# A chunked recurrence reordered around a Toeplitz matrix with its own memory, and page gathers issued ahead

### What is the reference?

```python
def ssm_mixer(u, s0_re, s0_im, lw):
    ...
    bu_re = jnp.einsum('btgc,gpc->btgp', uf, bb_re)
    bu_im = jnp.einsum('btgc,gpc->btgp', uf, bb_im)
    ...
    pr, pim, xr, xi = lax.associative_scan(_complex_affine_combine, (a_t_re, a_t_im, bu_re, bu_im), axis=1)
    ...
    y = jnp.einsum('btgp,gcp->btgc', xr, c_re) - jnp.einsum('btgp,gcp->btgc', xi, c_im)
    y = y.reshape(bsz, t, SSM_WIDTH) + lw['ssm_d'].astype(f32) * u.astype(f32)
    ...
def attention_sample(...):
    ks_bt = sel_blocks(pad_rows(cat(past_ks, ks_new), SEL_BLOCK))
    vs_bt = sel_blocks(pad_rows(cat(past_vs, vs_new), SEL_BLOCK))
    ...
    o = nsa_block(q, pos, gates, kc, vc, kc_end, ks_bt, vs_bt, kw_all, vw_all, kwpos, n_sel)
```

### What does the change do?

A new order in the recurrence, split transfers, and gathers at other places.

The rotation table is laid out by group and then chunk. The Toeplitz matrix and its rows get memory of their own; zeros are written to the matrix and only its nonzero part is transferred, in two halves of 16 groups. TensorE computes four of the eight transfer-row blocks between the transposes and four after the inputs, does the swap of each part after the inputs of the next, and adds the state product onto the Toeplitz product in PSUM. The loads of the compression weights stand earlier. Stores of the result are split at group 21, the late part standing in the next stage. In sample attention the third pair's first pages are gathered in the prompt attention stage, its other pages by two queues, and the fourth pair's keys and values in separate transfers.

```diff
@@ -91,7 +91,7 @@
-    s.rc, s.rs = (k.mixT[:, 4 * n:4 * n + 4].rearrange("p i t -> p (i t)")[:, 0:64 * GROUPS].rearrange("p (c g) -> p c g", c=64)
+    s.rc, s.rs = (k.mixT[:, 4 * n:4 * n + 4].rearrange("p i t -> p (i t)")[:, 0:64 * GROUPS].rearrange("p (g c) -> p g c", c=64)
@@ -477,12 +477,8 @@
-        hz = rows[0:CH].rearrange("p (g z n) -> p g z n", g=GROUPS, z=2)
-        yu = rows[:, 0:GROUPS * CHUNKS].rearrange("p (g c) -> p g c", c=CHUNKS)
-
-        tz = A.rearrange("p g j c -> p g (j c)")
+        hz = sb("toeplitz_rows", [CH, GROUPS, P])
+        tz = sb("toeplitz", [P, GROUPS, P])
 
         vs = k.cmp[:].rearrange("p a s n -> p (a s n)").rearrange("p (g c) -> p g c", c=CHUNKS)
         z, w = zw[:, 0], zw[:, 1]
...
         @block.sync
         def _(sp):
-            sp.wait_ge(hz_ready, 1)
-            for j in range(8):
-                zeros = (8 - j) * CH
-                sp.dma_start(tz[CH * j:CH * j + CH],
-                             hz.rearrange("c g z n -> c g (z n)")[:, :, zeros:zeros + P]).then_inc(tz_ld, 16)
-            sp.wait_ge(t_free, 5)
-            sp.dma_start(k.cmp_w1[:, 1], k.d["cmp_w1"][:, 1]).then_inc(k.cmp_ld, 16)
+            sp.wait_ge(tr_done, 8)
+            for dst, src in ((k.cmp_w1, k.d["cmp_w1"]), (k.cmp_w2, k.d["cmp_w2"]), (k.cmp_pe, k.d["cmp_pe"])):
+                sp.dma_start(dst, src).then_inc(k.cmp_ld, 16)
+            sp.wait_ge(tz_zero, 1)
+            for half in range(2):
+                at = slice(16 * half, 16 * half + 16)
+                sp.wait_ge(hz_ready, half + 1)
+                for j in range(8):
+                    sp.dma_start(tz[CH * j:CH * j + CH, at, CH * j:P], hz[:, at, 0:P - CH * j]).then_inc(tz_ld[half], 16)
+            sp.wait_ge(t_done, 5)
             sp.dma_start(k.w_glu, k.d["w_glu"]).then_inc(k.glu_ld, 16)
+            sp.wait_ge(y_free, 3)
+            store_y(sp, k, 0, 21, range(8))
             sp.wait_ge(st_ready, 2)
             sp.dma_start(k.o["ssm_state"], st[:]).then_inc(k.stored, 16)
             k.n_stored += 16
-            sp.wait_ge(y_free, 5)
-            for j in range(4):
-                sp.dma_start(y_rows(j), y[CH * j:CH * j + CH]).then_inc(k.y_st, 16)
 
         @block.gpsimd
         def _(pool):
-            pool.memset(hz[:, :, 0, :], 0.0).then_inc(hz_zero, 1)
-
+            pool.memset(tz[:], 0.0).then_inc(tz_zero, 1)
+
+            def direct_term(half):
+
+                at = slice(16 * half, 16 * half + 16)
+                nc.gpsimd.tensor_tensor(hz[:, at, 0:CH], hz[:, at, 0:CH], dI[:, at], ALU.add).then_inc(hz_ready, 1)
+
+            pool.wait_ge(d_ready, 1)
+            pool.wait_ge(h_free, 4)
+            direct_term(0)
...
+                    if n == 4:
+                        pool.wait_ge(h_free_late, 4)
+                        direct_term(1)
...
         def _(act):
-                nc.scalar.activation(ms_[:, 4 * i:4 * i + 4, :], ps[:, i % 3, :].rearrange("p (g n) -> p g n", g=4),
+                nc.scalar.activation(ms_[:, 4 * i:4 * i + 4, :], ps[:, 5 + i % 3, :].rearrange("p (g n) -> p g n", g=4),
...
-            for i in range(8):
-                act.wait_ge(h_done, i + 1)
-                nc.scalar.activation(hz[:, 4 * i:4 * i + 4, 1, :], ps[0:CH, 3 + i % 3, :].rearrange("p (g n) -> p g n", g=4),
-                                     ACT.Copy).then_inc(h_free, 1)
-            for q, (g0, g1) in enumerate(VCH):
+            def input_copy(q):
+                g0, g1 = VCH[q]
                 act.wait_ge(v_done, q + 1)
                 nc.scalar.activation(vs[:, g0:g1, :], ps[:, q, 0:(g1 - g0) * CHUNKS].rearrange("p (g c) -> p g c", c=CHUNKS),
                                      ACT.Copy).then_inc(v_free, 1)
+
+            def transfer_copy(i):
+            for q in range(5):
+                input_copy(q)
+            for i in range(4, 8):
+                transfer_copy(i)
+
+            act.wait_ge(st_ready, 1)
             for q, (g0, g1) in enumerate(VCH):
-                act.wait_ge(t_done, q + 1)
-                nc.scalar.activation(yu[:, g0:g1, :], ps[:, q, 0:(g1 - g0) * CHUNKS].rearrange("p (g c) -> p g c", c=CHUNKS),
-                                     ACT.Copy).then_inc(t_free, 1)
-
-            act.wait_ge(t_free, 5)
-            for dst, src in ((k.cmp_w1[:, 0], k.d["cmp_w1"][:, 0]), (k.cmp_w2, k.d["cmp_w2"]), (k.cmp_pe, k.d["cmp_pe"])):
-                act.dma_start(dst, src).then_inc(k.cmp_ld, 16)
-            act.wait_ge(y_free, 5)
-            for j in range(4, 8):
-                act.dma_start(y_rows(j), y[CH * j:CH * j + CH]).then_inc(k.y_st, 16)
+                act.wait_ge(y_done, q + 1)
+                nc.scalar.activation(y[:, g0:g1, :], ps[:, q, 0:(g1 - g0) * CHUNKS].rearrange("p (g c) -> p g c", c=CHUNKS),
+                                     ACT.Copy).then_inc(y_free, 1)
...
+            tt(dI, k.ident[0:CH, 0:CH].unsqueeze(1).to_broadcast([CH, GROUPS, CH]),
+               dT[:].unsqueeze(2).to_broadcast([CH, GROUPS, CH]), ALU.mult).then_inc(d_ready, 1)
+            for i in range(4):
+                dve.wait_ge(h_done, i + 1)
+                nc.vector.tensor_copy(hz[:, 4 * i:4 * i + 4], ps[0:CH, i, :].rearrange("p (g n) -> p g n", g=4)).then_inc(h_free, 1)
+            mg = bc4[:].rearrange("p a g c -> p (a g c)").rearrange("p (g c) -> p g c", c=64)
+            v(nc.vector.tensor_copy(mg, m8[:].unsqueeze(2).to_broadcast([P, GROUPS, 64])))
+            v(nc.vector.memset(mg[:, :, 0:1], 0.0))
                 dve.wait_ge(v_free, q + 1)
-                v.go(tt(z[:, g0:g1, :], vs[:, g0:g1, 0:64], gc(rc, g0, g1), ALU.mult))
+                v.go(tt(z[:, g0:g1, :], vs[:, g0:g1, 0:64], rc[:, g0:g1], ALU.mult))
                 dve.wait_ge(sw_done, q + 1)
...
-            mg = bc4[:].rearrange("p a g c -> p (a g c)").rearrange("p (g c) -> p g c", c=64)
-            v(nc.vector.tensor_copy(mg, m8[:].unsqueeze(2).to_broadcast([P, GROUPS, 64])))
-            v(nc.vector.memset(mg[:, :, 0:1], 0.0))
             nc.vector.tensor_tensor_scan(w.rearrange("p g c -> p (g c)"), mg.rearrange("p g c -> p (g c)"),
...
@@ -598,21 +612,12 @@
...
-                if q in (2, 3, 4):
-                    add(q - 2)
-
-            add(3)
-            add(4)
         @block.tensor
         def _(pe):
...
+                pe.wait_ge(tz_ld[0], 128)
+                if g1 > 16:
+                    pe.wait_ge(tz_ld[1], 128)
+                for g in range(g0, g1):
+                    mm = nc.tensor.matmul(ps[:, q, CHUNKS * (g - g0):CHUNKS * (g - g0 + 1)], tz[:, g, :], k.U[:, g, :],
+                                          start=(g == g0), stop=False, skip_group_check=True)
+                mm.then_inc(t_done, 1)
+
+            def output(q):
+                g0, g1 = VCH[q]
+                pe.wait_ge(ss_ready, q + 1)
+                for g in range(g0, g1):
+                    mm = nc.tensor.matmul(ps[:, q, CHUNKS * (g - g0):CHUNKS * (g - g0 + 1)],
+                                          cp[:, g, 1:9, :].rearrange("p l c -> p (l c)"), ss[:, g, :], start=False,
+                                          stop=(g == g1 - 1), skip_group_check=True)
+                mm.then_inc(y_done, 1)
+
+            def turned(i):
+
                 if i >= 3:
                     pe.wait_ge(tr_free, i - 2)
                 for g in range(4 * i, 4 * i + 4):
...
+
+            for i in range(8):
+                turned(i)
+                if i % 2:
+                    transfer(i // 2)
+            pe.wait_ge(k.u_loaded, 128)
+            inputs(0)
+            for q in range(1, 5):
+                inputs(q)
+                swapped(q - 1)
+            swapped(4)
+            for i in range(4, 8):
+                transfer(i)
+            pe.wait_ge(h_free_late, 4)
+            pe.wait_ge(v_free, 5)
+            toeplitz(0)
+            toeplitz(1)
+            for q in range(3):
+                turned_back(q)
+            toeplitz(2)
+            turned_back(3)
+            toeplitz(3)
+            turned_back(4)
+            toeplitz(4)
+            for q in range(5):
+                output(q)
+
+
+def store_y(eng, k, g0, g1, steps):
+
+    y = k.cmp[:].rearrange("p a s n -> p (a s n)").rearrange("p (g c) -> p g c", c=CHUNKS)
+    for j in steps:
+        eng.dma_start(k.d["y_scr"][CH * g0:CH * g1, j, :].rearrange("(g c) n -> c g n", c=CH),
+                      y[CH * j:CH * j + CH, g0:g1]).then_inc(k.y_st, 16)
+
+
+def gather_pages(eng, dst, pool, pages, first, loaded, groups=4, lo=0, hi=256):
 
     with eng.Fori(0, groups) as i:
         at = [eng.value_load(pages[0:1, bass.ds(4 * i + (first + n), 1)], min_val=0, max_val=POOL - 1) for n in range(4)]
         for n in range(4):
-            eng.dma_start(dst[:, bass.ds(4 * i + n, 1), :].rearrange("p o f -> p (o f)"),
-                          pool[bass.ds(at[n], 1)].rearrange("o p f -> (o p) f")).then_inc(loaded, 16)
+            eng.dma_start(dst[:, bass.ds(4 * i + n, 1), lo:hi].rearrange("p o f -> p (o f)"),
```

(147 more changed lines are left out.)

13 lines of the change are left out of this document (4 added, 9 removed).

### What does the profiler show before the change?

The page is one execution under the profiler, slowest core; times in us unless marked ns, Lnnn a source line. Parts: engine busy times, 40 slices in busy tenths (PEclk is TensorE's granted clock), DMA queues, the critical chain, the costliest instruction groups (busy, mean ns, idle before and its releaser), DMA issues. The chain is left out here.

```text
span 2356.0 us, 36614 instructions
## 1 busy us (share of the span) xinstructions
PE 2159.2 (92%) x11561; PEld 1894.3 (80%) x11561; DVE 1667.9 (71%) x3771; ACT 837.3 (36%) x1565; POOL 738.0 (31%) x651
## 2 busy tenths in 40 slices
PE   7986998876799999996999899999999999999989
PEld 5555887543599889996888788998899999999978
DVE  6556122656465368998999677887998989898853
ACT  2130122552332223344887333332332333333331
POOL 0520221203133355552444222223433333333303
PEclk9997799778899999997999899999999999999999
DMA  5206433505223234334666777888887878787711
GB/s 214 26 29 133 147 108 116 178 1 176 100 79 92 87 129 155 132 134 179 195 195 185 289 296 296 307 305 316 297 304 282 305 281 309 278 311 278 271 58 41
DMA packets 194282, 448.24 MB, mean 190 GB/s; under 512 B 26433, under 2 KB 109635, under 8 KB 184643
## 3 DMA queue, kind: packets, MB, share of 16 engines
q1 hardware_dynamic: 137314, 222.02, 28.7%
q0 software_dynamic: 44288, 156.92, 19.6%
q10 hardware_dynamic: 12576, 67.97, 7.3%
HBM read 394.07 MB, written 54.80 MB: 191 GB/s over the span
## 5 line engine op out<-in xcount | busy, mean ns | idle before, releaser
L2788 PE MATMUL e_ps<-w_hi,v_hi 128*128 128x448 f32 x512 | 190.2, 372 | 11.8 <-DVE w_lo L2656 7.1
L2477 ACT ACTIVATE v_hi<-v_raw 128x512 fp32r<-128x512 f32 x256 | 158.6, 624 | 99.1 <-PE e_ps L2800 47.1
L1646 PE MATMUL e_ps<-x_hi,u_hi 128*128 128x448 f32 x512 | 187.9, 367 | 5.5 <-DVE u_lo L2586 5.5
L2800 PE MATMUL e_ps<-w_hi,v_hi 128*128 128x448 f32 x512 | 187.7, 367 | 4.4 <-issue 4.4
L2788 PE MATMUL e_ps<-w_lo,v_hi 128*128 128x448 f32 x512 | 189.1, 369 | 0.0
L2788 PE MATMUL e_ps<-w_hi,v_lo 128*128 128x448 f32 x512 | 189.1, 369 | 0.0
L1646 PE MATMUL e_ps<-x_lo,u_hi 128*128 128x448 f32 x512 | 187.6, 366 | 0.0
L1646 PE MATMUL e_ps<-x_hi,u_lo 128*128 128x448 f32 x512 | 187.6, 366 | 0.0
L2800 PE MATMUL e_ps<-w_hi,v_lo 128*128 128x448 f32 x512 | 187.6, 366 | 0.0
L2800 PE MATMUL e_ps<-w_lo,v_hi 128*128 128x448 f32 x512 | 187.6, 366 | 0.0
L1994 POOL TENSOR_TENSOR r_u_lo<-r_u_raw,r_u_hi 128x1024 fp32r<-128x1024 f32 x50 | 136.3, 2727 | 145.1 <-ACT r_u_hi L1946 145.1
(11 more groups left out here) (577 smaller groups left out, 5655.5 us busy)
## 6 DMA issues: line engine op xcount, KB each, us to landing
v_raw<-in_v_tab ACTq DMA_DIRECT2D x62, 1024.0 KB, 7.5
u_raw<-in_u_tab SPq DMA_DIRECT2D x64, 512.0 KB, 6.2
mixT<-gate_scr SPq DMA_DIRECT2D x32, 896.0 KB, 6.2
gate_scr<-gate_stage SPq DMA_DIRECT2D x13, 2048.0 KB, 9.3
r_u_raw<-in_u_tab SPq DMA_DIRECT2D x50, 512.0 KB, 3.9
gelu_scr<-mixT SPq DMA_DIRECT2D x32, 448.0 KB, 2.7
acts_and_rows<-gelu_scr SPq DMA_DIRECT2D x16, 896.0 KB, 8.1
m_w_raw<-in_w_mix SPq DMA_DIRECT2D x24, 512.0 KB, 3.5
```

The source lines that it names most:

```text
L1646: mm = pe.matmul(out, as_r(u), as_r(x[:, i, 0:TD]), start=(i == 0 and n == 0), stop=(i == KD - 1 and n == 2))
L2477: nc.scalar.activation(as_r(v_hi[:, c % 4]), v_raw[:, c // 4, c % 4], ACT.Copy).then_inc(v_hi_made, 1)
L2788: mm = nc.tensor.matmul(ps[:, c, 0:TD], as_r(v[:, c % 4, e]), as_r(w[b][:, e]), start=(first and e == 0 and n == 0), stop=(last and e == E ...
L2800: mm = nc.tensor.matmul(ps[:, 4 + c % 4, 0:TD], as_r(v[:, c % 4, e]), as_r(w[b][:, e]), start=(e == 0 and n == 0), stop=(e == EG - 1 and n ...
```

### How fast was the old version?

| what | us |
|---|---|
| median of 3 runs | 2358.27 |
| the profiled execution, its own time | 2357.71 |
| its span in the trace | 2356.0 |
| recurrence, from 161 to 227 us of the span: length, TensorE busy, VectorE busy | 66.00, 44.73, 34.26 |
| GLU, compression, prompt attention, 227 to 531 us: length, TensorE busy, VectorE busy | 304.00, 268.85, 122.22 |
| sample attention, 531 to 620 us: length, TensorE busy, VectorE busy | 89.00, 61.94, 47.93 |

### What was predicted before the run?

The prediction took the recurrence to be bound by a chain through VectorE and TensorE, and sample attention by a wait for the fourth pair's keys; 2358.3 - 13 - 12 gave about 2333 us, range 2323 to 2346.

### Did it help?

The edit saved 1.0% of the run time.

The changed kernel took 2332.42 us (median of 6 runs, 2330.55 to 2345.05) against 2357.12 us before (median of 6, 2353.73 to 2360.04): a ratio of 0.9899, 95% interval 0.9881 to 0.9917.

A forecast was written before the change was run, and what follows sets the result against it.

The forecast's parts named there:

- 13 us in the recurrence: Recurrence stage: the saving expected from the new order and the early Toeplitz groups, 13 us, with 9 to 17 possible.
- The scan about 10 us earlier: Recurrence, VectorE: 4.90 us wait gone, 1.23 us copy moved ahead, some 3.6 us of transfer rows put behind inputs.
- Behind it, 14 of 32 groups of the Toeplitz product are already done, worth 3.2 us: Recurrence, TensorE behind the scan: 14 of 32 groups already done, taking 3.2 us off the 7.26 us Toeplitz product.
- Half of the matrix in 5 us by bytes or 9 by count: Recurrence, matrix transfer: half takes 5 us by bytes, 9 by count; TensorE may wait a few microseconds after the scan.
- The end of the stage: Recurrence end: other stores on the same queue mostly replace the old, so only about 1 us of 5.73 goes.
- Sample attention: Fourth pair: 11.08 us idle goes, products fall from 6.19 to near 4.5 us, values just in time; 12 us saved.
- The way to a slower end: Second-half transfers queue behind weight loads and row stores; sample wait moves to values: about 2365 us, chance of slower 0.03.

### Why was the prediction right, and the step of it that failed?

The forecast was 2333 us, from 13 us in the recurrence and 12 us in sample attention; 2332.42 us came out, and the traces show 11.1 and 13.3 us in those two stages. The main cause is two waits of TensorE, each behind work that could be done earlier: the wait for the scan, whose end came 10.5 us sooner after the stage's start, and the wait of 11.08 us for the fourth pair's pages, which went to zero. With the recurrence's edits alone that stage took 55.35 us instead of 66.30 and sample attention stayed at 88.55; with the gathers alone sample attention took 74.82 us instead of 88.46 and the recurrence stayed at 66.11. In the stages the two gains are separate and add up; the whole times of those two kernels (ratios 0.9975 and 0.9941 to the kernel before, 0.9899 for the whole change) scatter too widely to show it.

That the forecast came within 1 us is in part luck. The recurrence brought 1.9 us less than forecast and sample attention 1.3 us more, and the two profiled executions differ by 22.0 us where the medians differ by 24.7.

- **The scan about 10 us earlier: right.** From the stage's first product it began after 33.88 us before and after 23.39 us now. Of these 10.5 us, 3.8 lie ahead of the input products, which started 13.68 us after the stage began before and 9.87 us now, because four of the eight blocks of transfer rows (3.67 us) were put behind them. The other 6.7 us lie between the input products and the scan (20.20 and 13.52 us): the swaps stand between the inputs, VectorE's first wait for a swap fell from 4.90 to 1.14 us, and the copy of 1.2 us was moved ahead. The new layout of the rotation table is a part of the 6.7: with the old layout put back, the larger rotations took about 0.94 us instead of 0.62 and the scan began 1.44 us later.
- **"Behind it, 14 of 32 groups of the Toeplitz product are already done, worth 3.2 us": this step failed.** The forecast let TensorE wait for the second half of the matrix, if for any. It waited for the first, which landed at 189.06, when the scan had been done since 188.28. The 14 groups stand ahead of the turn back in TensorE's order, so the turn back began at 195.07, 6.8 us after the scan's end instead of at once, and VectorE was idle for 6.37 us. From the start of the turn back to the end of the last output product it took 22.2 us before and 16.6 us now, so the work done earlier, and the sums that VectorE no longer makes, did pay; the wait ahead of it took more. From the end of the scan to the end of the last output product it took 22.3 us before (199.36 to 221.63) and 23.4 us now (188.28 to 211.66): nothing gained there, 1.1 us lost.
- **Half of the matrix in 5 us by bytes or 9 by count: counted wrong.** By bytes 5 us is right (0.59 of 2.1 MB), but each half takes eight transfers, as many as the whole matrix took before the change in 18.34 us of issuing, so by count it should have been 18 us. The eight issues of the first half took 13.3 us (172.93 to 186.19), those of the second 7.5 us (188.82 to 196.30). Counted rightly, 18 us from the first issue at 172.93 would have ended behind the scan.
- **The end of the stage: about 1 us expected, 1.7 us found.** TensorE's wait for the next stage went from 5.73 to 4.03 us; the stores moved to the sync queue still end the stage, with 4.70 us of issues and the state's store behind them.
- **Sample attention: right, 13.3 us for 12.** The wait of 11.08 us went, and the key products fell further than expected, from 6.19 to 3.60 us instead of 4.5. The values, gathered later, came in time. With the keys split but the third pair gathered in the old place the stage took 80.11 us, 8.4 us less than before, with a wait of 3.16 us for window loads that stood behind key pages in the queue; with the third pair ahead but no split it took 88.43 us, waited 10.59 us and saved nothing. So the split alone brings most of the gain, the early gather alone none of it, and the last 5 us need both. The split lets the keys start before the buffer's values are used; the early gather frees the queue that has to carry them.
- **The way to a slower end** (weights and row stores ahead of the matrix hold the recurrence back, the values come late) happened in small: 3.84 us of waiting for the matrix, and no wait for the values.

What made the first half late is only in part settled. From its first issue at 172.93 it took 16.1 us to land; the second half, the same bytes, was issued from 188.82 on and was needed without a wait at 199.19, so it took 10.4 us at most. The 2 MB of weights just ahead in the same queue are not the main cause: with them moved behind the matrix it landed 27.8 us after the stage's start instead of 28.6. In the same stretch five stores of 256 KB go out through the gpsimd queue; that those are the cause was argued from the trace and not tried. Nor was another order of TensorE's work tried, with the turn back ahead of the 14 groups.

The cost of the late half is more than its wait. After 3.84 us of idle time the 28 matmuls of the first 14 groups took 6.22 us, where 28 of the input products, of the same shape, had taken 3.35. In the stretches of the trace after (length, granted clock, DMA share, GB/s):

```profile
184.00:188.00 4.00, 1.00 0.38 70
188.00:192.00 4.00, 0.56 0.46 78
192.00:196.00 4.00, 0.50 0.62 115
```

the granted clock falls from 1.00 to 0.50, the lower of its two levels (1.2 GHz), and stands at 1.00 again from 199.2 to 204.0. The Trainium skill, "TensorE: Matmul & The Clock Gate", section "Part 1: The HAM clock gate", says that throttled is the default state of this clock and that activity releases it; the trace agrees, with 0.50 right after the wait. Before the change the turn back, behind 12.17 us of idle time, ran at a granted clock of 0.65 too, so what the low clock adds is about 2.9 us, in those 28 matmuls. An estimate from these rows: with the first half there at 185.22, when TensorE was ready for it, the 14 groups would have taken 3.35 us and ended at 188.6, with the scan, and the turn back would have begun 6.5 us sooner. In sample attention the clock shows as well: the key products took 6.19 us behind the wait, at a granted clock of 0.58, and 3.60 us without one, at 1.00.

### What carries over to other kernels?

Ask of each wait whether the thing waited for is held back by the data, by a buffer, or by a queue, and expect to have to lift more than one: here the split of keys and values freed the buffer and the earlier gather freed the queue, the first alone brought 8.4 of 13.3 us, and the second alone nothing. When work is put into a gap ahead of a critical product, check that its own input arrives in that gap: a product that waits in an in-order engine holds back what stands behind it, and here that cost what the earlier work saved. Count the transfers of a piece as well as its bytes.

### What was not expected of the hardware?

- The transfers that spread 16 partitions over 128 moved at 94 to 98 GB/s when they ran almost alone before the change (182 to 194 us, runs of 512 B), and at 101 GB/s when they did so after it (194 to 196 us; of the 1619 packets from 194 us on, 1598 are under 512 B). The shorter runs were not slower. Both rates are far below the 410 GB/s that the same DMA engines moved from 172 to 176 us after the change, while the weights were loading.
- Gathering half a page costs the queue as much as a whole one: 16 issues of the sync engine took 17.43 us (keys) and 18.78 us (values) for halves of 64 KB and 17.37 to 17.44 us for pages of 128 KB. The split therefore doubles the queue's time; with the third pair still in the same queue, TensorE waited 3.16 us for the window loads behind the key pages.
